# A hybrid attention layer: native products with V in two column groups, the gate's sum moved, the output in two banks

**Profiler page.** How to read it: one execution, slowest core, us unless ns; L and a number is a source line. 1 busy time by engine, 2 the same in 40 slices (tenths; PEclk the granted TensorE clock), 3 DMA queues, 4 the chain that set the end, 5 groups by cost and what they waited for, 6 DMA issues and landing times.

```text
span 175.1 us, 2875 instructions; the slowest of 8 cores (173.7 to 175.1 us)
## 1 busy us (share of the span) xinstructions
PE 164.5 (94%) x1099; PEld 119.4 (68%) x1099; DVE 85.6 (49%) x179; ACT 65.8 (38%) x136; POOL 48.8 (28%) x43
## 2 busy tenths in 40 slices
PE   6988699999999999999999999999999999999980
PEld 6953565677666886578898997778888865455420
DVE  0363514753453469996600064994664378115102
ACT  2140422333332158717030262379645330225210
POOL 3000505444313402899841230232242000000001
PEclk9999999999999999999999999999999999999998
DMA  4999999999999992899584292124842999991001
GB/s 93 262 288 331 341 344 328 340 321 327 289 310 320 336 345 114 209 251 309 203 246 174 95 280 109 57 89 138 312 183 37 339 263 331 346 313 60 0 4 60
DMA packets 13565, 39.80 MB, mean 227 GB/s; under 512 B 2032, under 2 KB 2416, under 8 KB 13552
## 3 DMA queue, kind: packets, MB, share of 16 engines
q1 hardware_dynamic: 13408, 39.57, 70.4%
q10 hardware_dynamic: 144, 0.05, 0.2%
HBM read 39.35 MB, written 0.26 MB: 226 GB/s over the span
## 4 chain that ended last, share of the span: by engine, by line
PE 57%; issue 24%; DVE 7%; DMA 6%; ACT 2%; POOL 1%; SPq 0%; POOLq 0%; DVEq 0%; ACTq 0%
PE bank L888 14%; PE bank L890 12%; PE bank L889 12%; DMA xT<-in_xT 6%; PE bank L1004 4%; PE bank L916 3%; PE bank L1047 2%; PE bank L937 2%; PE bank L1199 1%; PE bank L1182 1%; PE bank L1156 1%; PE bank L926 1%; DVE h_lo L619 1%; ACT h_hi L393 1%; POOL w_lo L337 1%
## 5 line engine op out<-in xcount | busy, mean ns | idle before, releaser
L337 POOL TENSOR_TENSOR w_lo<-raw,w_hi 128x768 fp32r<-128x768 f32 (+2 forms) x24 | 36.9, 1543 | 53.6 <-ACT w_hi L380 53.5
L888 PE MATMUL bank<-h_hi,w_hi 128*128 128x512 f32 x64 | 26.7, 417 | 1.5 <-DVE h_lo L619 1.3
L890 PE MATMUL bank<-h_hi,w_lo 128*128 128x512 f32 x64 | 25.2, 394 | 0.0
L889 PE MATMUL bank<-h_lo,w_hi 128*128 128x512 f32 x64 | 25.1, 393 | 0.0
L888 PE MATMUL bank<-w_hi,h_hi 128*128 128x264 f32 (+1 forms) x64 | 23.0, 359 | 0.0
L889 PE MATMUL bank<-w_lo,h_hi 128*128 128x264 f32 (+1 forms) x64 | 21.6, 337 | 0.0
L890 PE MATMUL bank<-w_hi,h_lo 128*128 128x264 f32 (+1 forms) x64 | 21.5, 336 | 0.0
L380 ACT ACTIVATE w_hi<-raw 128x768 fp32r<-128x768 f32 (+2 forms) x24 | 16.5, 695 | 8.7 <-DMA raw<-in_w 6.1
L888 PEld LDWEIGHTS bank<-h_hi,w_hi 128*128 128x128 f32 x64 | 12.0, 188 | 6.5 <-issue 3.2
L502 ACT ACTIVATE pT<-bank 128x512 f32<-128x512 f32 x12 | 7.2, 596 | 22.8 <-PE bank L1182 22.8
L1004 PE MATMUL bank<-raw,h_own 128*64 128x512 f32 x64 | 15.0, 598 | 0.0
(11 more groups left out here) (195 smaller groups left out, 246.2 us busy)
## 6 DMA issues: line engine op xcount, KB each, us to landing
raw<-in_ada SPq DMA_DIRECT2D x16, 512.0 KB, 13.1
raw<-in_wq SPq DMA_DIRECT2D x8, 512.0 KB, 13.3
raw<-in_gate SPq DMA_DIRECT2D x8, 512.0 KB, 3.8
raw<-in_wz SPq DMA_DIRECT2D x8, 512.0 KB, 7.3
raw<-in_wo SPq DMA_DIRECT2D x8, 512.0 KB, 7.3
raw<-in_w SPq DMA_DIRECT2D x8, 384.0 KB, 12.7
raw<-in_w2nd SPq DMA_DIRECT2D x8, 260.0 KB, 7.2
raw<-in_fv SPq DMA_DIRECT2D x8, 256.0 KB, 4.1
```

Source lines behind the costliest of these rows:

```text
L337: pool.tensor_tensor(w_lo[:, s, 0:w], raw[:, UNIT[u] % NRAW, 0:w], w_hi[:, s, 0:w].bitcast(F32), ALU.subtract).then_inc(split_done, 1)
L888: pe.matmul(dst, l_hi, r_hi, start=start, stop=False)
L889: pe.matmul(dst, l_hi, r_lo, start=False, stop=False)
L890: return pe.matmul(dst, l_lo, r_hi, start=False, stop=stop)
```

**Timings so far.**

| engine | busy, us | share of the span |
|---|---|---|
| TensorE (PE) | 164.5 | 94% |
| TensorE weight loads (PEld) | 119.4 | 68% |
| VectorE (DVE) | 85.6 | 49% |
| ScalarE (ACT) | 65.8 | 38% |
| GpSimd (POOL) | 48.8 | 28% |

**Reference program.**

```python
def hybrid_layer(x, c, ...):                      # x (1, 512, 1024) float32
    shift, scale, gate = split(silu(c) @ w_ada + b_ada, 3)
    h = rms_norm(x, g_pre) * (1 + scale) + shift
    fq, fk, fv, ff, fz, nq, kc, vc, ks, vs, kw, vw, ng, nz = split(h @ w_in)
    o_fox = fox_attention(fq, fk, fv, log_sigmoid(ff + b_forget))   # 8 heads of 64: softmax(q k + decay) v
    y_fox = o_fox * silu(fz)
    # 8 native heads of 64, 2 heads of keys and values; three branches, each softmax(q k) v:
    # compressed blocks (c), selected blocks (s; 8 blocks of 64, all are selected), window of 512 (w)
    o_nsa = sigmoid(ng)[0] * oc + sigmoid(ng)[1] * o_sel + sigmoid(ng)[2] * ow
    y_nsa = o_nsa * silu(nz)
    y = concat(y_fox, y_nsa) @ w_out
    return x + gate * rms_norm(y, g_post)
```

**Patch.** The product with V of a native instance uses two column groups of 64 with 64 columns of pT each, as that of the Fox heads does. The gate's sum moves from instance 8 to instance 11, and the VectorE work on it goes behind the first half of the gated Fox heads; z's SiLU product moves from instance 10 to 11, the native transposes and the gate transposes change their waits and places, and the banks are dealt out anew. The output projection writes two banks of 256 columns instead of one of 512; the last two chunks of Wout first finish the first bank, then the second, and ScalarE squares and VectorE multiplies each bank by itself.

```diff
-        OF_BANK, YT_BANK, G_BANK, OUT_BANK, ZT_BANK = (bank[0], bank[3]), bank[1], bank[1], bank[2], bank[7]
+        OF_BANK, YT_BANK, G_BANK, OUT_BANK = (bank[0], bank[3]), bank[1], bank[7], (bank[2], bank[4])
+        ZT_BANK = bank[0][:, 256:512]
...
-            act.wait_ge(o_ready, 1)
-            act.activation(o_sb[:, :], OUT_BANK[:, :], ACT.Square, accum_out=ssq[:, 0:1]).then_inc(osq_done, 1)
+            for half in range(2):
+                act.wait_ge(o_ready, half + 1)
+                act.activation(o_sb[:, 256 * half:256 * half + 256], OUT_BANK[half][:, 0:256], ACT.Square,
+                               accum_out=ssq[:, half:half + 1]).then_inc(osq_done, 1)
...
                 if s == N_NSA:
+                    mix_branches()
+                if s == NI - 1:
+                    dve.wait_ge(z_tanh, 1)
+                    dve.scalar_tensor_tensor(sz[:, :], sz[:, :], 1.0, Z_BANK[:, :], ALU.add, ALU.mult).then_inc(sz_done, 1)
+                    gated_nsa()
+                    gated_fox(0)
                     dve.wait_ge(rows_in, 16)
                     dve.wait_ge(g_ready, 1)
                     link(dve.tensor_tensor(gg[:, :], G_BANK[:, :], rows[:, 0, :], ALU.add))
                     dve.tensor_tensor(gg[:, :], gg[:, :], rows[:, 1, :], ALU.mult).then_inc(gg_done, 1)
-                    mix_branches()
-                if s == N_NSA + 2:
-                    dve.wait_ge(z_tanh, 1)
-                    dve.scalar_tensor_tensor(sz[:, :], sz[:, :], 1.0, Z_BANK[:, :], ALU.add, ALU.mult).then_inc(sz_done, 1)
-                if s == NI - 1:
-                    gated_nsa()
-                    gated_fox(0)
             gated_fox(1)
-            dve.wait_ge(osq_done, 1)
             dve.wait_ge(gg_done, 1)
-            dve.tensor_tensor(o_sb[:, :], OUT_BANK[:, :], gg[:, :], ALU.mult).then_inc(omul_done, 1)
+            for half in range(2):
+                c = slice(256 * half, 256 * half + 256)
+                dve.wait_ge(osq_done, half + 1)
+                dve.tensor_tensor(o_sb[:, c], OUT_BANK[half][:, 0:256], gg[:, c], ALU.mult).then_inc(omul_done, 1)
...
-                        last = pe.matmul(ON_BANK[:, o0:o0 + HD], pT[:, s % 2, kt * P:kt * P + P], vnf[:, kt, v0:v0 + HD],
-                                         start=(kt == 0), stop=(kt == NT - 1))
+                        for a in range(2):
+                            c0 = kt * P + HD * a
+                            last = pe.matmul(ON_BANK[HD * a:HD * a + HD, o0:o0 + HD], pT[:, s % 2, c0:c0 + HD],
+                                             vnf[:, kt, v0:v0 + HD], start=(kt == 0), stop=(kt == NT - 1))
...
-                for h in range(2):
-                    last = pe.matmul(OUT_BANK[HD * h:HD * h + HD, :], yT[:, n, HD * a:HD * a + HD],
-                                     w[:, 512 * h:512 * h + 512], start=(k == 0), stop=(k == KD - 1))
+                for half in halves:
+                    for h in range(2):
+                        c = 512 * h + 256 * half
+                        last = pe.matmul(OUT_BANK[half][HD * h:HD * h + HD, 0:256], yT[:, n, HD * a:HD * a + HD],
+                                         w[:, c:c + 256], start=(k == 0), stop=(k == KD - 1))
...
                 if s == N_NSA:
-                    gate_sum()
+                    z_part(0)
...
                 if s == N_NSA + 3:
-                    gate_transposes()
+                    gate_sum()
...
                 if s == N_NSA:
                     compressed_products()
-                    z_part(0, 1)
+                    z_part(1)
...
+            gate_transposes()
+            transposes(NI - 1)
             project(0)
-            transposes(NI - 1)
+            values(NI - 1)
             project(1)
-            values(NI - 1)
...
-            project(6)
-            project(7).then_inc(o_ready, 1)
+            project(6, (0,))
+            project(7, (0,)).then_inc(o_ready, 1)
+            project(6, (1,))
+            project(7, (1,)).then_inc(o_ready, 1)
             pe.wait_ge(osq_done, 1)
-            pe.matmul(bank[5][:, 0:1], kon[:, K_PAIR:K_PAIR + P], ssq[:, 0:1], start=True, stop=True).then_inc(osum_ready, 1)
+            pair = kon[:, K_PAIR:K_PAIR + P]
+            pe.matmul(bank[5][:, 0:1], pair, ssq[:, 0:1], start=True, stop=False)
+            pe.wait_ge(osq_done, 2)
+            pe.matmul(bank[5][:, 0:1], pair, ssq[:, 1:2], start=False, stop=True).then_inc(osum_ready, 1)
```

More of the change, by code:

```diff
@@ L159, in core_program @@
         rinv = sb("rinv", [P, NI])
-        ssq = sb("ssq", [P, 2])
+        ssq = sb("ssq", [P, 3])
         rstd_o = sb("rstd_o", [P, 1])
@@ L360, in _ @@
             pool.wait_ge(ovar_done, 1)
-            pool.tensor_tensor(rstd_o[:, :], ssq[:, 1:2], mhalf[:, 0:1], ALU.pow).then_inc(orstd_done, 1)
+            pool.tensor_tensor(rstd_o[:, :], ssq[:, 2:3], mhalf[:, 0:1], ALU.pow).then_inc(orstd_done, 1)
         @block.scalar
@@ L810, in gated_nsa @@
                 yn = yT[:, 0:2, :].rearrange("p n t -> p (n t)")
-                dve.tensor_tensor(yn, yn, ZT_BANK[:, 0:256], ALU.mult).then_inc(yn_done, 1)
+                dve.tensor_tensor(yn, yn, ZT_BANK, ALU.mult).then_inc(yn_done, 1)
             def gated_fox(half):
@@ L863, in _ @@
                     dve.tensor_tensor(gg[:, :], gg[:, :], rows[:, 1, :], ALU.mult).then_inc(gg_done, 1)
-                    mix_branches()
-                if s == N_NSA + 2:
-                    dve.wait_ge(z_tanh, 1)
-                    dve.scalar_tensor_tensor(sz[:, :], sz[:, :], 1.0, Z_BANK[:, :], ALU.add, ALU.mult).then_inc(sz_done, 1)
-                if s == NI - 1:
-                    gated_nsa()
-                    gated_fox(0)
             gated_fox(1)
-            dve.wait_ge(osq_done, 1)
             dve.wait_ge(gg_done, 1)
-            dve.tensor_tensor(o_sb[:, :], OUT_BANK[:, :], gg[:, :], ALU.mult).then_inc(omul_done, 1)
+            for half in range(2):
+                c = slice(256 * half, 256 * half + 256)
+                dve.wait_ge(osq_done, half + 1)
+                dve.tensor_tensor(o_sb[:, c], OUT_BANK[half][:, 0:256], gg[:, c], ALU.mult).then_inc(omul_done, 1)
             dve.wait_ge(osum_ready, 1)
-            dve.tensor_scalar(ssq[:, 1:2], bank[5][:, 0:1], 1.0 / DM, EPS, ALU.mult, ALU.add).then_inc(ovar_done, 1)
+            dve.tensor_scalar(ssq[:, 2:3], bank[5][:, 0:1], 1.0 / DM, EPS, ALU.mult, ALU.add).then_inc(ovar_done, 1)
             dve.wait_ge(orstd_done, 1)
-            dve.wait_ge(omul_done, 1)
+            dve.wait_ge(omul_done, 2)
             dve.wait_ge(xres_in, 16)
@@ L1233, in gate_sum @@
                 pe.wait_ge(gate_acc, KD)
-                pe.wait_ge(fv_act, 2)
+                pe.wait_ge(y_mixed, 1)
                 for h in range(2):
@@ L1242, in native_transposes @@
                 pe.wait_ge(y_mixed, 1)
-                pe.wait_ge(gg_done, 1)
+                pe.wait_ge(fv_act, 2)
                 for n in range(2):
@@ L1254, in gate_transposes @@
                 pe.wait_ge(sz_done, 1)
-                pe.wait_ge(y_mixed, 1)
                 for n in range(2):
@@ L1266, in y_transposes, with project @@
                   .then_inc(yT_ready, 1)
-            def project(k):
+            def project(k, halves=(0, 1)):
                 w = wait_raw(("wo", k))
@@ L1276, in project @@
                 pe.wait_ge(sz_done, 1)
+                pe.wait_ge(exp_done, NI - 1)
                 n, a = k // 2, k % 2
-                for h in range(2):
-                    last = pe.matmul(OUT_BANK[HD * h:HD * h + HD, :], yT[:, n, HD * a:HD * a + HD],
-                                     w[:, 512 * h:512 * h + 512], start=(k == 0), stop=(k == KD - 1))
+                for half in halves:
[3 more added lines that the diff above has]
+                                         w[:, c:c + 256], start=(k == 0), stop=(k == KD - 1))
                 return last
```

**Forecast.** TensorE was taken to bound the kernel from the first native instance to the last product with Wout. 2.5 + 0.4 + 0.35 - 0.15 = 3.1 us less gave 173.8 us, between 172.9 and 175.0.

**After the run.** New time over old: 0.9947, so faster.

The changed kernel takes 176.38 us (median of 20 executions, 175.2 to 177.48); the kernel before took 177.11 us beside it. The ratio is 0.9947, interval 0.9931 to 0.9963: 0.9 us faster, 0.7 to 1.2. 3.1 us had been forecast. The ratio is close to that of the means; one of the 20 executions before took 179.75 us, and without it the means lie 0.8 us apart, as the medians lie 0.7 us apart. The scatter has grown: of the 20 executions before, 18 lay between 176.84 and 177.52 us; now they are spread over 2.3 us.

What follows compares the result with a forecast made beforehand.

Steps and rivals of the forecast that it cites:

- The native product: Product with V of 8 native instances: 1.00 us falls to 0.64 in column groups, 2.9 us in all, about 2.5 staying.
- The one product that is lost: After the first native product TensorE already waits 0.31 us for pcT's copy, which comes no earlier: one of eight savings lost.
- Gate, squares and projection: Instance 11 and kernel end: 0.4 us from the gate's sum, 0.35 from squares in halves, less 0.15 for the projection.
- the 0.35 us that were forecast: Kernel end: second half's square saves about 0.2 us, VectorE freed before the scalar step 0.15 us.
- TensorE's wait of 0.39 us for a copy of pT: Between last-but-one transposes and their product with V: the gate's sum moved there should remove the wait, 0.4 us.
- 0.15 us had been allowed: Output projection: cost of twice as many matmuls, of 256 columns, whose weight loads should stay hidden.
- The rival: Projection's 256-column matmuls cost nearly as much as 512; with last instance's longer chain 4 us or more back, 178 us; slower 0.03.

**Why the forecast of 3.1 us was wrong.**

The main cause of the small gain: the native product with V in two column groups saves 1.2 us of the run, not 2.5, because seven of its 8 products stand between matmuls of another tile shape (rows and columns of the weights), and a change of shape costs TensorE 0.1 to 0.2 us each time. And of the 1.8 us by which the program is shorter, another 0.7 to 0.9 us do not arrive: the time of an execution outside the span of its instructions has grown. A late fetch of instructions goes with that; that it is the cause is not shown.

**The native product (forecast 2.5 us, measured 1.2).** This is the step that failed. The forecast took the record lengths, 1.00 us for a native product whole and 0.64 us for the Fox heads' product, which is in groups already, and called the difference of 0.36 us the saving of each. That lengths of pipelined records overlap was not the error: from its start to that of the next work the native product takes 0.84 us and the Fox product 0.46 us, a difference of 0.38 us. The error was the place. The Fox product stands between projections in groups of 64 columns, the native one between matmuls of 128. In groups there, it takes 0.62 us, not 0.46. Its first weight load no longer runs under the matmul ahead (it was 0.22 us early, now it is not early at all), nor does that of the transposes behind it (0.11 us early, now 0). From the last matmul ahead to the first behind the transposes it takes 1.35 us instead of 1.42; where scores of 64 rows follow, which are a change of shape in either kernel, 0.93 instead of 1.16 us. Only the last of the eight, with the gate's sum in groups of 64 ahead of it, saves as much as was forecast for each, 0.42 us for 0.36.

With this product alone put into the kernel before, the ratio was 0.9940, and the time from the forget transposes (ahead of the first Fox values) to the last sum of squares was 1.16 us shorter. With groups and whole matmuls alternating inside the product, twice the changes of shape, the kernel was 1.5% slower than before: it is the changes that cost, not the groups. The Trainium skill's page "TensorEngine Tiling (Array Packing)" says under Key Properties that a switch of the tiling mode, unlike one of the tile, drains TensorE; the trace agrees, with 0.1 to 0.2 us for one switch, a price that the page does not give.

**The one product that is lost.** The forecast gave up one of the eight savings, because behind the first product TensorE waits for the copy of pcT (the transposed probabilities of the compressed branch). Right: that wait grew from 0.31 to 0.54 us and took back what the first product saved.

**Gate, squares and projection (forecast 0.6 us, measured 0.6).** With the changed kernel's native product put back to 128 columns, the time to the last sum of squares is 0.47 us shorter than before, and the way from there to the store 0.16 us. The end gave the 0.35 us that were forecast: the square of a half takes 0.38 us for 0.60, and the scalar step no longer waits for VectorE. The rest of the sum came out partly by luck. TensorE's wait of 0.39 us for a copy of pT, which the gate's sum was to fill, went, but the longer chain in the last instance costs 0.19 us in front of the first projection; and the projections in halves, for which 0.15 us had been allowed, cost next to nothing: the last four take 3.67 us for 3.65.

**The rival.** The forecast saw the projection in halves, with the longer chain of the last instance, as the danger, 4 us or more. The halves were harmless, and the chain cost the 0.19 us.

**What the forecast did not look at: the time outside the span.** It took the saving in the span for the saving in the time. The time of the changed kernel is 2.0 to 3.5 us above its longest span, 2.8 us on the mean, that of the kernel before 2.0 to 2.1 us. The change puts 98 more matmul records on TensorE (1,197 for 1,099), each with a weight load, and four of its eight cores fetch a tenth packet of 16 KB of instructions, three of them only 1.0 to 2.2 us after their last instruction. In the one execution that was profiled, the slowest core fetches it last of all, and the time is 3.1 us above its span. With the warm-up products of the changed kernel made wide, 84 instructions fewer and the rest untouched, the tenth packet is gone, the time outside is 2.02 to 2.13 us in every execution, and the ratio is 0.9916 for 0.9947. So the excess and the packet went together. It is not shown that the one makes the other: the changed kernel was not run on the two chips of the other kernels, where the time outside is at most 2.15 us in all executions but one, its packet is seen in one execution alone and ends after the time outside is over, and a packet of 8 KB that comes 1.0 to 1.3 us behind the end of the kernel before costs nothing that can be seen. Lengthening the kernel before to 2,509 instructions, one fewer than the changed kernel has, brought no tenth packet, so whether the number of instructions alone draws it was not settled either. The Trainium skill's page "Runtime: NRT & Kernel Launch" says under "Instruction fetch mechanics" that instructions come in blocks of 16 KiB through a DMA queue of the sequencer and that crossing into the next block is mostly hidden. The trace agrees for the nine packets inside the span, which no wait in the profile is put down to; for one behind the end no run here shows it.

**What to carry to other kernels.**

Price a change of tile shape by the distance from the start of the matmul before to the start of the one after, in the place where it will stand, not by the lengths of records elsewhere; splitting a short product into column groups pays most when its neighbours are in groups too (0.42 us here, against 0.07 to 0.23 us elsewhere), or, by the price of a change, when the product is long against 0.2 us. Compare time minus longest span before and after: when it moves or scatters, look outside the schedule too. A program whose instruction packets reach its end may be helped by a few instructions fewer anywhere, even in its warm-up; here that is likely, not shown.

**What the runs showed of the hardware that was not expected.**

- The first weight load of a matmul in another tile shape is not overlapped: 0.22 and 0.11 us of lead fall to 0. An alternation of the shapes costs 2.6 us in 8 products. A product in groups of the same sizes takes 0.62 us among matmuls of 128 columns and 0.46 us among matmuls of 64.
- The time outside the span is not fixed: 1.97 to 2.15 us in the other kernels, but for one execution of 2.58 us, and 2.01 to 3.47 us in the changed one, in 14 of 20 executions more than 2.7 us. A 16 KB fetch of instructions that starts 2.2 us behind the last instruction goes with it in the profiled execution; what links the two is open.
- At the very start, 18 records of 512 columns take 9.8 to 11.0 us on the eight cores: the first ten 6.3 to 7.6 us, the other eight 3.4 us, 0.43 us each. 44 records of 128 columns take 6.8 to 8.1 us there. So widths cannot be traded one for one at the start. The granted clock is 1.00 all through, so the profile does not say why the first are slower.
